# Sixteen experts on one core: products pass by pass, and all low parts of the weights made on VectorE

### What is the reference?

```python
D_MODEL = 1024; SEQ = 1024; DEPTH = 2
N_EXPERTS = 16; TOP_K = 2; EXPERT_FF = 512

def expert_block(args):          # xc: rows of the tokens routed to expert e
    xc, e = args
    return (jax.nn.silu(xc @ w_gate[e]) * (xc @ w_up[e])) @ w_down[e]
```

### Which lines change?

In a chunk, TensorE runs for each of the hidden pieces the high-high pass over all 8 row blocks, then the pass with the low part of x, then the one with the low part of the weight; it waits for each part just ahead of its pass. The down product goes over both column halves pass by pass in the same manner. VectorE makes the low part of piece 0 of the next expert too, after the low part of the next chunk's x and ahead of its copy of y; GpSimd makes none. On VectorE the low part of the hidden's second half comes ahead of the low part of piece 5.

```diff
--- before.py
+++ after.py
@@ -485,7 +485,7 @@
             loaded = [sem(f"piece_loaded{q}") for q in range(NR)]
 
             hi_done, hi_first, hi_last = sem("piece_hi"), sem("first_piece_hi"), sem("last_piece_hi")
-            lo_done, lo_pool = sem("piece_lo"), sem("first_piece_lo")
+            lo_done, lo_first = sem("piece_lo"), sem("first_piece_lo")
             with nc.Block() as block:
                 @block.sync
                 def _(sp):
@@ -584,7 +584,7 @@
 
                     st.did(v.memset(slot_i[:, SLOTS:SLOTS + NT + 1], 0))
                     dve.wait_ge(hi_first, 1)
-                    v.tensor_tensor(wlo[:, 0], raw[:, 0], whi[:, 0].bitcast(f32), ALU.subtract).then_inc(lo_pool, 1)
+                    v.tensor_tensor(wlo[:, 0], raw[:, 0], whi[:, 0].bitcast(f32), ALU.subtract).then_inc(lo_first, 1)
                     dve.wait_ge(tabled, 1)
                     st.did(v.tensor_copy(slot_i[:, 0:SLOTS], ps[:, 3, 0:SLOTS]))
 
@@ -643,7 +643,7 @@
                 def wait_lo(eng, e, q):
 
                     if q == 0:
-                        eng.wait_ge(lo_pool, e + 1)
+                        eng.wait_ge(lo_first, e + 1)
                     else:
                         eng.wait_ge(lo_done, e * NV + q)
 
@@ -684,12 +684,7 @@
                     gather(1)
                     pool.wait_ge(y_filled, (SLOTS - SEQ * TOPK // P) // NT * 16)
 
-                    def first_lo(e):
-                        pool.wait_ge(hi_first, e + 1)
-                        nc.gpsimd.tensor_tensor(wlo[:, 0], raw[:, 0], whi[:, 0].bitcast(f32), ALU.subtract).then_inc(lo_pool, 1)
-
                     def body(e, j, first, ahead):
-                        ahead(lambda: first_lo(e + 1))
                         pool.wait_ge(y_act, j + 2)
                         pool.wait_ge(y_dve, j + 2)
                         pool.sem_inc(rows_seen, 1)
@@ -709,15 +704,32 @@
                             last = nc.tensor.transpose(ps[:, k // 4, (k % 4) * P:(k % 4 + 1) * P], xg[:, k * P:(k + 1) * P], ident)
                         last.then_inc(turned, 1)
 
-                    def hidden(j, e, q, done, ks=range(KD)):
-
-                        if ks[0] == 0:
-                            wait_lo(pe, e, q)
-                        for k in ks:
-                            w = slice(k * FH, (k + 1) * FH)
-                            last = three_passes(ps[:, q, 0:FH], xhi[:, k], xlo[:, k], whi[:, q, w], wlo[:, q, w], k == 0, k == KD - 1)
-                        if ks[-1] == KD - 1:
-                            last.then_inc(done, 1)
+                    def wait_hi(e, q):
+
+                        if q == 0:
+                            pe.wait_ge(hi_first, e + 1)
+                        elif q == 5:
+                            pe.wait_ge(hi_last, e + 1)
+                        else:
+                            pe.wait_ge(hi_done, e * 4 + q)
+
+                    def hidden_highs(e, q):
+
+                        wait_hi(e, q)
+                        for k in range(KD):
+                            nc.tensor.matmul(ps[:, q, 0:FH], xhi[:, k], whi[:, q, k * FH:(k + 1) * FH], start=(k == 0), stop=False)
+
+                    def hidden_low_x(q):
+
+                        for k in range(KD):
+                            nc.tensor.matmul(ps[:, q, 0:FH], xlo[:, k], whi[:, q, k * FH:(k + 1) * FH], start=False, stop=False)
+
+                    def hidden_low_w(e, q, done):
+
+                        wait_lo(pe, e, q)
+                        for k in range(KD):
+                            last = nc.tensor.matmul(ps[:, q, 0:FH], xhi[:, k], wlo[:, q, k * FH:(k + 1) * FH], start=False, stop=(k == KD - 1))
+                        last.then_inc(done, 1)
 
                     def transpose_hidden(j, h):
                         pe.wait_ge(a_ready, j * 2 + h + 1)
@@ -725,36 +737,48 @@
                             last = nc.tensor.transpose(ps[:, 4 + h, f * P:(f + 1) * P], a_[:, h, f * P:(f + 1) * P], ident)
                         last.then_inc(ta[h], 1)
 
-                    def down(e, h, col):
-
-                        for f in range(2):
-                            w = slice(f * D + col * HALF, f * D + (col + 1) * HALF)
-                            last = three_passes(ps[:, 6 + col], ahi[:, 2 * h + f], alo[:, 2 * h + f], whi[:, 4 + h, w], wlo[:, 4 + h, w],
-                                         h == 0 and f == 0, h == 1 and f == 1)
+                    def down(h, a, w, first=False, end=False):
+
+                        for col in range(2):
+                            for f in range(2):
+                                n_ = slice(f * D + col * HALF, f * D + (col + 1) * HALF)
+                                last = nc.tensor.matmul(ps[:, 6 + col], a[:, 2 * h + f], w[:, 4 + h, n_], start=(first and f == 0), stop=(end and f == 1))
                         return last
 
                     transpose_rows(0)
 
                     def body(e, j, first, ahead):
+                        pe.wait_ge(xhi_ready, j + 1)
+                        hidden_highs(e, 0)
                         pe.wait_ge(xlo_ready, j + 1)
-                        hidden(j, e, 0, gd[0])
-                        hidden(j, e, 1, ud[0])
-                        hidden(j, e, 2, gd[1])
-                        hidden(j, e, 3, ud[1], range(KD // 2))
+                        hidden_low_x(0)
+                        hidden_low_w(e, 0, gd[0])
+                        for q, done in ((1, ud[0]), (2, gd[1])):
+                            hidden_highs(e, q)
+                            hidden_low_x(q)
+                            hidden_low_w(e, q, done)
+                        hidden_highs(e, 3)
+                        hidden_low_x(3)
                         transpose_hidden(j, 0)
-                        hidden(j, e, 3, ud[1], range(KD // 2, KD))
-                        pe.wait_ge(alo_ready, j * 2 + 1)
-                        wait_lo(pe, e, 4)
+                        hidden_low_w(e, 3, ud[1])
+                        pe.wait_ge(ahi_ready, j * 2 + 1)
+                        wait_hi(e, 4)
                         pe.wait_ge(y_act, j + 1)
                         pe.wait_ge(y_dve, j + 1)
-                        down(e, 0, 0)
+                        down(0, ahi, whi, first=True)
+                        pe.wait_ge(alo_ready, j * 2 + 1)
+                        down(0, alo, whi)
                         transpose_hidden(j, 1)
                         transpose_rows(j + 1)
-                        down(e, 0, 1)
+                        wait_lo(pe, e, 4)
+                        down(0, ahi, wlo)
+                        pe.wait_ge(ahi_ready, j * 2 + 2)
+                        wait_hi(e, 5)
+                        down(1, ahi, whi)
                         pe.wait_ge(alo_ready, j * 2 + 2)
+                        down(1, alo, whi)
                         wait_lo(pe, e, 5)
-                        down(e, 1, 0)
-                        down(e, 1, 1).then_inc(d_done, 1)
+                        down(1, ahi, wlo, end=True).then_inc(d_done, 1)
 
                     chunks(pe, body)
 
@@ -844,6 +868,10 @@
                         f = "p f n -> p (f n)"
                         nc.vector.tensor_tensor(alo[:, 2 * h:2 * h + 2].rearrange(f), ps[:, 4 + h, 0:2 * P], ahi[:, 2 * h:2 * h + 2].rearrange(f).bitcast(f32), ALU.subtract).then_inc(alo_ready, 1)
 
+                    def first_lo(e):
+                        dve.wait_ge(hi_first, e + 1)
+                        nc.vector.tensor_tensor(wlo[:, 0], raw[:, 0], whi[:, 0].bitcast(f32), ALU.subtract).then_inc(lo_first, 1)
+
                     dve.sem_inc(y_dve, 1)
                     split_lo(0, 1)
                     split_lo(0, 2)
@@ -856,10 +884,11 @@
                         first(lambda: split_lo(e, 4))
                         a_lo(j, 0)
                         gated(j, 1)
+                        a_lo(j, 1)
                         first(lambda: split_lo(e, 5))
-                        a_lo(j, 1)
                         h_part(j + 1)
                         x_lo(j + 1)
+                        ahead(lambda: first_lo(e + 1))
                         dve.wait_ge(d_done, j + 1)
                         dve.wait_ge(y_free, j + 1)
                         nc.vector.tensor_copy(ysb[:, HALF:D], ps[:, 7]).then_inc(y_dve, 1)
```

### What did one profiled run look like?

How to read it: one execution, slowest core, us unless ns; L and a number is a source line. 1 busy time by engine, 2 the same in 40 slices (tenths; PEclk the granted TensorE clock), 3 DMA queues, 4 the chain that set the end, 5 groups by cost and what they waited for, 6 DMA issues and landing times. The chain is left out here.

```text
span 3131.2 us, 39247 instructions
## 1 busy us (share of the span) xinstructions
PE 2594.7 (83%) x12942; PEld 1877.8 (60%) x12943; DVE 1728.5 (55%) x1877; ACT 1183.3 (38%) x1546; POOL 945.0 (30%) x736
## 2 busy tenths in 40 slices
PE   2599838889589889946999999999999859988872
PEld 1379726657378788835455445445455448887772
DVE  6488865545575665552345345345345453556676
ACT  0421133341365554532134144144133333555663
POOL 0132059963032222230044044044035001232333
PEclk9899969999699999965999999999999879999996
DMA  9411013350475666550211211111111043557676
GB/s 396 152 40 44 10 37 107 119 178 30 175 281 209 239 263 241 201 215 19 93 27 54 67 27 54 47 39 50 55 37 27 34 179 137 214 197 298 262 291 226
DMA packets 96046, 420.66 MB, mean 134 GB/s; under 512 B 10560, under 2 KB 27456, under 8 KB 67808
## 3 DMA queue, kind: packets, MB, share of 16 engines
q1 hardware_dynamic: 77088, 343.17, 30.4%
q0 software_dynamic: 18880, 76.55, 6.8%
HBM read 379.19 MB, written 48.89 MB: 137 GB/s over the span
## 5 line engine op out<-in xcount | busy, mean ns | idle before, releaser
L194 PE MATMUL ps<-w_low,x_high 128*128 128x256 f32 x1504 | 439.2, 292 | 18.9 <-DVE x_low L835 17.9
L195 PE MATMUL ps<-w_high,x_low 128*128 128x256 f32 x1504 | 429.2, 285 | 0.0
L196 PE MATMUL ps<-w_high,x_high 128*128 128x256 f32 x1504 | 428.7, 285 | 0.0
L825 DVE TENSOR_TENSOR w_low<-w_raw,w_high 128x2048 fp32r<-128x2048 f32 x160 | 407.8, 2576 | 26.0 <-ACT w_high L771 24.3
L771 ACT CAST w_high<-w_raw 128x2048 fp32r<-128x2048 f32 x184 | 347.9, 1907 | 128.5 <-DMA w_raw<-in_experts 127.6
L1879 PE MATMUL ps<-work 128*128 128x512 f32 x768 | 335.5, 595 | 13.0 <-DMA work<-in_ssm_xbc 9.4
L2018 POOL TENSOR_SCALAR work<-work,small 128x256 f32<-128x256 f32 x128 | 167.2, 1306 | 496.9 <-DMA work<-acs_rows 264.3
L194 PEld LDWEIGHTS ps<-w_low,x_high 128*128 128x128 f32 x1504 | 291.8, 194 | 36.7 <-issue 31.4
L195 PEld LDWEIGHTS ps<-w_high,x_low 128*128 128x128 f32 x1504 | 292.2, 194 | 0.4
L196 PEld LDWEIGHTS ps<-w_high,x_high 128*128 128x128 f32 x1504 | 292.0, 194 | 0.0
L1879 PEld LDWEIGHTS ps<-work 128*128 128x128 f32 x768 | 144.8, 191 | 189.4 <-issue 179.6
(11 more groups left out here) (401 smaller groups left out, 5202.4 us busy)
## 6 DMA issues: line engine op xcount, KB each, us to landing
w_raw<-in_experts SPq DMA_DIRECT2D x192, 1024.0 KB, 6.1
work<-in_ada_w SPq DMA_DIRECT2D x6, 4096.0 KB, 18.8
work<-in_ada_w SPq DMA_DIRECT2D x96, 256.0 KB, 2.7
yrows<-work POOLq DMA_DIRECT2D x47, 512.0 KB, 3.0
work<-acs_rows SPq DMA_DIRECT2D x16, 1024.0 KB, 8.6
work<-in_ssm_xbc SPq DMA_DIRECT2D x24, 512.0 KB, 3.6
work<-in_hy_in SPq DMA_DIRECT2D x10, 1024.0 KB, 4.8
hrows<-work SPq DMA_DIRECT2D x4, 2048.0 KB, 6.9
```

The source lines that it names most:

```text
L194: nc.tensor.matmul(out_, lh, rl, start=start, stop=False)
L195: nc.tensor.matmul(out_, ll, rh, start=False, stop=False)
L196: return nc.tensor.matmul(out_, lh, rh, start=False, stop=stop)
L825: nc.vector.tensor_tensor(wlo[:, q], raw[:, slot[q]], whi[:, q].bitcast(f32), ALU.subtract).then_inc(lo_done, 1)
```

### How long did it take before?

| | us |
|---|---|
| time, median of 3 | 3140.39 (3140.23 to 3143.47) |
| time of the profiled execution | 3132.95 |
| span of the profiled execution | 3131.2 |
| TensorE matmul busy | 2594.7 (83%) |
| VectorE busy | 1728.5 (55%) |
| ScalarE busy | 1183.3 (38%) |
| GpSimd busy | 945.0 (30%) |

### Did it help?

Run time went up by 3.2%.

The changed kernel took 3240.16 us (median, 3237.66 to 3242.28) against 3140.31 us for the kernel before in the same runs: a ratio of 1.0322, 95% interval 1.0309 to 1.0335. It is 100 us slower. The kernel before took 3140.3, 3137.9 and 3136.2 us (medians) in the three sets of runs behind this document, so a difference between kernels of two sets is good to about 2 to 4 us.

What follows compares the result with a forecast made beforehand. It took a loop through VectorE, a load and ScalarE, not TensorE alone, to bound the experts' stretches. 73 - 47 = +26 us, plus 4 for the load of piece 0, gave 3170 us, range 3105 to 3210.

Steps and rivals of the forecast that it cites:

- The loop: In the experts' stretches, VectorE's low part of piece 1, piece 4's load, ScalarE, then gating set the time: 23.3 us a turn.
- Plus 73 us for the subtraction ahead of piece 1: On VectorE, piece 0's low part, 2.28 us, ahead of piece 1 lengthens every expert's loop, 32 times: +73 us.
- Plus 4 us for the load of piece 0: Among the loads, that of piece 0 now runs just ahead of that of piece 4: 4 us added.
- Minus 47 us for the end of GpSimd's slowing: On VectorE, 160 subtractions are no longer slowed while GpSimd subtracts: about 47 us in all taken away.
- Nothing for the new order of the hidden's low part and piece 5: TensorE's wait for the hidden's low part, 33.6 us in layer 0, goes, but it waits for x instead: little won.
- Starting on the high part of x: Gains some hundred ns in a chunk, which the later transpose of the second half gives back.
- The way to the other side: Load slack absorbs later piece 1; 47 us slowing and half of 67 us waits return: about 3085 us; faster 0.30.

### Why was the prediction right in direction and wrong in size?

The main cause, first. The low part of a weight piece is what frees its raw buffer for the next load. The change made piece 0's low part at the end of an expert, behind the low part of the next x, where GpSimd had made it in the middle of the last chunk. So the load of piece 0 ran just ahead of the load of piece 4, and that one came late to ScalarE, to VectorE's gating and to TensorE. With that subtraction moved into an idle gap of VectorE further ahead, and nothing else changed, the kernel went from 3240.2 to 3141.9 us: 98 us, about as much as the whole loss of 100 us. A second cost in the change, the order of two VectorE steps (55.5 us, measured in the kernel with the subtraction in the gap), is hidden by a gain of about 50 us. The end of VectorE's slowing by GpSimd and the new passes on TensorE stand behind that gain together; no run parts them.

- **The loop.** The prediction said that a loop of VectorE, a load and ScalarE sets the pace of an expert, and not TensorE alone. Right: in one expert compared, the time from one low part of piece 1 on VectorE to the next went from 23.3 to 27.1 us, and over all experts these turns grew by 107 us, of 109 us between the two traces. By the Trainium skill, page "Perfetto Trace Analysis", section "Optimization Strategy", one looks for the gap on an engine and for what it waits on; here that leads from TensorE's wait (118.0 us for the gating) over ScalarE's (233.2 us for loads) to a subtraction on VectorE.
- **Plus 73 us for the subtraction ahead of piece 1.** Mis-sized. The subtraction stands there 30 times and not 32, which makes 68 us of work; and a spare pass of the same 2.28 us, put in that place in the kernel with the subtraction in the gap, cost 18.8 us. A later piece 1 does make the load of piece 4 go later, but the time from piece 1's start to the gating then shrank from 11.0 to 9.7 us.
- **Plus 4 us for the load of piece 0.** This is the step that failed. The term was named, and sized at a twentieth: the late freeing of raw buffer 0 costs 75 to 80 us (3240.2 less the 3160.7 us with the spare pass; 75 us with each against the kernel before of its own set of runs). In one expert piece 4 reached ScalarE 7.9 us after its buffer was free instead of 5.0 us, and the DMA engines worked at a share of 0.17 in the last chunk ahead of it where they had worked at 0.30. With the two loads exchanged in the queue, the time from piece 1 to the gating fell from 11.9 to 9.9 us, but the kernel only to 3206.4 us, as pieces 0 and 5 became late instead. The size could have been estimated from the traces before: a load of 1 MB took 6.1 us from issue to landing, and one that starts a VectorE pass (2.3 us) and a copy (0.7 us) ahead of another is still moving when the other starts; an estimate of about 3 us more for 30 loads is 90 us. The Trainium skill, page "DMA: Bandwidth & Descriptors", section "Queues, rings and completion order", says that on each DMA engine the descriptors of one queue are consumed in ring order; the traces agree, as far as the 2.9 us longer landing shows it.
- **The clock behind a longer wait.** The prediction had no term for it. In the changed kernel TensorE waits 1.6 to 5.3 us for the gating of each of 30 experts, and in 25 of them the eight matmuls behind it took 1.38 to 2.06 us, against 1.19 or 1.20 us in the other five; where the granted clock was read, it was 0.50. With the spare pass the waits were 1.6 to 2.3 us, and 5 of the 30 ran slow. The matmul time of the whole kernel was 2627.0 us in the one and 2603.4 us in the other, so some 24 of the 75 to 80 us come in this way.
- **Minus 47 us for the end of GpSimd's slowing.** Right as a busy time: 407.8 less 360.2 is 47.6 us. As kernel time it is not shown by itself. With the low part of piece 0 in the gap and piece 5 first, the kernel took 3086.4 us against 3136.2 us before, 50 us less; but that kernel has the new passes on TensorE as well.
- **Nothing for the new order of the hidden's low part and piece 5.** Wrong. The prediction saw that TensorE's 69 us of wait would go (0.4 us is left), and that x would be waited for instead. It missed that VectorE, which has to wait for the hidden's second half in any case, now waits with 2.28 us of work left undone behind it: 2.29 us idle in the expert shown, 198.0 us in all against 106.6 us before. Undoing that order alone, in the kernel with the subtraction in the gap, brought 55.5 us. There VectorE's wait for the hidden fell from 122.5 to 86.0 us, and TensorE's for the next x from 38.0 to 12.9 us.
- **Starting on the high part of x.** Said to gain little, and the waits show no gain: TensorE waits 36.7 us for the high part and 24.6 us for the low part of piece 0, where it had waited 17.9 us for the low part of x.
- **The way to the other side.** The prediction put it at about 3085 us, but its own terms (47 us of slowing and half of 67 us of waits) make 3140 - 47 - 34 = 3059 us.

In sum: about 50 us gained by the passes and by VectorE without GpSimd beside it, 55.5 us lost by the order, 98.3 us lost by the place of piece 0's low part: 104 us, for 100 measured. This sum goes from the kernel before to the changed one over two kernels between them, so it must close but for the drift between sets of runs, and it proves nothing by closing. What the passes on TensorE are worth by themselves was not run and stays open. With only piece 0's low part moved the kernel took 3190.2 us, 50 us less than the changed one; putting the order at 55.5 us, this leaves about nothing for the passes. With piece 0's low part given back to GpSimd the changed kernel took 3155.4 us, 17 us above the kernel before; by the same sum the passes gain some 38 us there. The two do not agree, so the order, the passes and the place are not worth the same in every kernel.

### What carries over to other kernels?

An operation that frees a buffer belongs where the load that it lets go finds the queue empty, and not where its result is first needed: here the same 2.28 us pass cost 98 us more in one place than in another, though a spare pass of its length cost only 19 us there. Where work moves to another engine, look in its timeline for the gap in which it waits for others; and do not put a wait ahead of work that is ready, even where another engine has long waited for the result. Price two loads that now go one behind the other from the trace (landing time and spacing), and when a change in the order of a queue only moves the wait, the loads have to start earlier.

### What did the runs show of the hardware?

VectorE's subtraction did not run beside GpSimd's at its usual speed. In the kernel before, GpSimd made the low part of piece 0 while VectorE made that of piece 5:

```profile
1149.03 4.96 POOL L689 TENSOR_TENSOR w_low<-w_raw,w_high 128x2048 fp32r<-128x2048 f32 x1 [6.23 <-ACT w_high L771]
```

```profile
1151.05 5.09 DVE L825 TENSOR_TENSOR w_low<-w_raw,w_high 128x2048 fp32r<-128x2048 f32 x1 [0.85 <-ACT w_high L771]
```

GpSimd ended at 1153.99 and VectorE at 1156.14, 2.15 us later, nearly the whole 2.28 us that this subtraction takes VectorE alone: it reads as if VectorE stood until GpSimd had ended. The Trainium skill, page "SBUF — State Buffer", section "SBUF: two separate sides", says that the port pair shared by the two is an exclusive lock, taken too by a VectorE operation with two SBUF inputs against a GpSimd operation that reads SBUF; this row agrees.

TensorE's matmul busy time rose from 2594.7 to 2627.0 us with the same 12942 instructions, at a mean granted clock of 0.911 instead of 0.928 in the two executions; in the kernel of 3086.4 us, with piece 0's low part in VectorE's gap and piece 5 first, it was 2575.2 us at 0.931. In the expert read, the granted clock was 1.00 up to 1176 us; TensorE waited 4.40 us for VectorE's gating, until 1177.74, and from 1178 to 1180 us the clock was 0.50, the lower of its two levels (1.2 GHz), and eight matmuls took 2.06 us instead of 1.12 us. So part of a wait returns as slower matmuls behind it: the pass with the weight's low part, whose last quarter follows the wait for the gating, took 304 ns a matmul, against 286 ns for the pass with the high parts.
